# Attention scores of a two-group hybrid layer: matmuls of 64 rows in pairs, or of 128 rows with zero-filled keys

## What was changed

The keys are stored twice, each copy with zeros in the other group's 64 rows, and a score matmul takes all 128 rows of the queries. GpSimd fills the zeros ahead of the products that write the keys, and writes a key block in two products of 64 rows. The second copy lies where the short FFN weights go, so their load moves from ahead of the attention stage to behind its last score matmul.

```diff
@@ Schedule.attention
             credit = min(credit, 8.0)
             fill()
+        self.put("ldshort", s, 2)
         while pending:
@@ Schedule.build
             self.unit(s, ("U", 3, 1), 0)
-            self.put("ldshort", s, 2)
@@ build_program
-        kT = view(16, 4)
+        kT = [view(16, 4), view(60, 4)]
@@ pool_program, short
                 if which == 2:
                     w.wait_ge(*after("dn", (s, 1, 0, NT - 1, 1)))
+                    w.wait_ge(*after("sc", (s, 255)))
@@ pool_program
                     pool.memset(Vt[:, :, 64:128], 1.0).then_inc(*tick("ones", s))
+                    w.wait_ge(*after("ones", s))
+                    pool.memset(kT[0][64:128, :], 0.0).then_inc(*tick("zeros", (s, 0)))
+                    w.wait_ge(*after("zeros", (s, 0)))
+                    pool.memset(kT[1][0:64, :], 0.0).then_inc(*tick("zeros", s))
                 elif kind == "mx":
...
-                    out = kT[:, b * 512:b * 512 + 512] if c == 0 else qT[:, c - 1, b * 512:b * 512 + 512]
...
-                    pool.tensor_tensor(out=out, in0=dd, in1=rs_, op=ALU.mult).then_inc(*tick("qk", (s, b, c)))
+                    if c == 0:
+                        w.wait_ge(*after("zeros", s))
+                        if b:
+                            w.wait_ge(*after("qk", (s, b - 1, 4)))
+                        pool.tensor_tensor(out=kT[0][0:64, b * 512:b * 512 + 512], in0=dd[0:64, :], in1=rs_[0:64, :], op=ALU.mult) \
+                            .then_inc(*tick("qk", (s, b, "low")))
+                        w.wait_ge(*after("qk", (s, b, "low")))
+                        pool.tensor_tensor(out=kT[1][64:128, b * 512:b * 512 + 512], in0=dd[64:128, :], in1=rs_[64:128, :], op=ALU.mult) \
+                            .then_inc(*tick("qk", (s, b, c)))
+                    else:
+                        w.wait_ge(*after("qk", (s, b, c - 1)))
+                        pool.tensor_tensor(out=qT[:, c - 1, b * 512:b * 512 + 512], in0=dd, in1=rs_, op=ALU.mult) \
+                            .then_inc(*tick("qk", (s, b, c)))
@@ tensor_program, scores
                     w.wait_ge(*after("qk", (s, 3, 4)))
+                    w.wait_ge(*after("zeros", s))
                 for h in range(2):
                     bk = (n % 2) * 2 + h
                     take(bk, ("exp", (s, n)))
-                    ins = pe.matmul(bank(bk), lhsT=kT[64 * h:64 * h + 64, kc * 128:(kc + 1) * 128],
-                                    rhs=qT[64 * h:64 * h + 64, c, qb * 512:qb * 512 + 512], start=True, stop=True)
+                    ins = pe.matmul(bank(bk), lhsT=kT[h][:, kc * 128:(kc + 1) * 128], rhs=qT[:, c, qb * 512:qb * 512 + 512],
+                                    start=True, stop=True)
```

## What the kernel has to compute

```python
def gqa_attention(q, k, v, q_norm, k_norm):          # 8 query heads, 2 key heads, head size 64, seq 2048
    q = rms_norm(q.reshape(b, s, N_Q_HEADS, HEAD_DIM), q_norm)
    k = rms_norm(k.reshape(b, s, N_KV_HEADS, HEAD_DIM), k_norm)
    q = apply_axial_rope(q, tables)
    k = apply_axial_rope(k, tables)
    scores = jnp.einsum('bqhgd,bkhd->bhgqk', q_blk, k).astype(jnp.float32) * scale
    p = jax.nn.softmax(scores, axis=-1).astype(v.dtype)
    return jnp.einsum('bhgqk,bkhd->bqhgd', p, v)

def reference(x, ...):
    x = x + 0.5 * swiglu(rms_norm(x, ffn1_norm), ...)
    u = rms_norm(x, mix_norm) @ w_in
    f_out = fourier_mixer(u[..., :o0], fnet_w, fnet_b)
    a_out = gqa_attention(u[..., o0:o1], u[..., o1:o2], u[..., o2:], q_norm, k_norm)
    x = x + jnp.concatenate([f_out, a_out], axis=-1) @ w_out
    x = x + 0.5 * swiglu(rms_norm(x, ffn2_norm), ...)
    return rms_norm(x, final_norm)
```

## Baseline

| what | before |
|---|---|
| time, median of 3 (lowest to highest) | 2857.51 us (2857.03 to 2858.66) |
| the profiled execution's own time, span of its slowest core | 2858.97 us, 2857.3 us |
| TensorE busy | 2710.2 us, 95% of the span |
| ScalarE busy, VectorE busy, GpSimd busy | 951.5, 1239.2, 183.6 us |
| score matmuls, line 830: count, busy | 1024 of 64x512, 201.2 us |
| value matmuls, line 843: count, busy | 1024 of 128x512, 301.2 us |
| exponentials, line 1111: count, busy, idle before them | 512, 514.1 us, 139.3 us |
| chain that ended last: share of TensorE | 87% |
| chain: line 843, line 830 | 8%, 5% |
| DMA of the short weights, 768 KB: issue to landing, median | 8.5 us |

### Profiler output for the unedited kernel

One profiled execution on the slowest core, in us unless ns is written; L12 is line 12 of the kernel. 1 busy time (PEld: TensorE's weight loads), 2 busy tenths in 40 slices (PEclk: granted clock), 3 DMA queues, 4 the chain that ended last, 5 costly groups with the idle time before them and its releaser, 6 DMA issues.

```text
span 2857.3 us, 38348 instructions; the slowest of 8 cores (2831.2 to 2857.3 us)
## 1 busy us (share of the span) xinstructions
PE 2710.2 (95%) x13048; PEld 1148.2 (40%) x13048; DVE 1239.2 (43%) x1818; ACT 951.5 (33%) x1255; POOL 183.6 (6%) x229
## 2 busy tenths in 40 slices
PE   5999999898999899999998999998989999999997
PEld 2444444442323344444443444444323233444443
DVE  2534344643223644343556343356322247343436
ACT  2211112576878111111232111126767861111113
POOL 1000000220001100000000000003100010000001
PEclk9899999999999999999998999999999999999999
DMA  8211223122120242113434220141121105022202
GB/s 206 38 42 25 45 45 96 36 67 71 42 75 13 40 94 45 21 24 61 104 88 134 44 45 14 31 126 53 25 71 46 71 16 89 1 45 45 45 1 118
DMA packets 45882, 164.24 MB, mean 57 GB/s; under 512 B 14528, under 2 KB 14912, under 8 KB 36736
## 3 DMA queue, kind: packets, MB, share of 16 engines
q0 software_dynamic: 11504, 77.21, 15.3%
q1 hardware_dynamic: 34192, 84.59, 8.4%
HBM read 209.36 MB, written 29.62 MB: 84 GB/s over the span
## 4 chain that ended last, share of the span: by engine, by line
PE 87%; issue 3%; DVE 3%; DMA 3%; ACT 3%; POOL 0%; SPq 0%; DVEq 0%; ACTq 0%; POOLq 0%
PE pp L983 21%; PE pp L960 20%; PE pp L964 20%; PE pp L843 8%; PE pp L830 5%; PE pp L921 3%; PE pp L997 2%; PE pp L856 2%; ACT arena L1111 1%; DMA thin<-den 1%; PE pp L887 1%; PE pp L898 1%; PE pp L818 1%; PE pp L955 1%; DMA xs<-x 1%
## 5 line engine op out<-in xcount | busy, mean ns | idle before, releaser
L1065 ACT ACTIVATE arena<-pp 128x512 f32<-128x512 f32 x352 | 209.8, 596 | 1513.7 <-PE pp L960 1467.2
L983 PE MATMUL pp<-arena 128*128 128x512 bf16 (+1 forms) x2816 | 664.9, 386 | 30.4 <-DVE xs L1276 22.8
L960 PE MATMUL pp<-hm,arena 128*128 128x512 bf16 x2688 | 649.9, 386 | 8.3 <-DMA arena<-ffn_groups 4.8
L964 PE MATMUL pp<-hm,arena 128*128 128x512 bf16 x2688 | 639.7, 381 | 0.0
L1262 DVE TENSOR_TENSOR arena<-pp,arena 128x512 bf16<-128x512 f32 x336 | 232.5, 692 | 903.3 <-PE pp L964 883.3
L1111 ACT ACTIVATE arena<-pp 128x1024 bf16<-128x1024 f32 x512 | 514.1, 1026 | 139.3 <-PE pp L830 96.0
L1276 DVE SCALAR_TENSOR_TENSOR xs<-pp,xs 128x512 f32<-128x512 f32 x768 | 504.9, 688 | 117.2 <-PE pp L983 74.0
L983 PEld LDWEIGHTS pp<-arena 128*128 128x128 bf16 (+1 forms) x2816 | 273.5, 98 | 405.5 <-issue 104.6
L960 PEld LDWEIGHTS pp<-hm,arena 128*128 128x128 bf16 x2688 | 264.1, 99 | 333.5 <-issue 28.9
L964 PEld LDWEIGHTS pp<-hm,arena 128*128 128x128 bf16 x2688 | 264.8, 99 | 323.1 <-issue 10.5
L843 PE MATMUL pp<-arena 128*128 128x512 bf16 x1024 | 301.2, 386 | 0.6 <-ACT arena L1111 0.6
(11 more groups left out here) (89 smaller groups left out, 1134.1 us busy)
## 6 DMA issues: line engine op xcount, KB each, us to landing
arena<-ffn_groups POOLq DMA_DIRECT2D x60, 1024.0 KB, 16.8
xs<-x SPq DMA_DIRECT2D x32, 512.0 KB, 10.2
y<-xs SPq DMA_DIRECT2D x32, 512.0 KB, 2.9
park<-xs SPq DMA_DIRECT2D x24, 512.0 KB, 2.9
xs<-park SPq DMA_DIRECT2D x24, 512.0 KB, 6.9
xs<-csmat SPq DMA_DIRECT2D x4, 2048.0 KB, 14.9
arena<-den SPq DMA_DIRECT2D x64, 128.0 KB, 2.9
xs<-rope SPq DMA_DIRECT2D x8, 512.0 KB, 4.6
```

Source lines behind the costliest of these rows:

```text
L960: ins = pe.matmul(bank(q), lhsT=wg[:, d, ci * 128:(ci + 1) * 128], rhs=rhs(d), start=(d == 0), stop=(d == 7))
L964: ins = pe.matmul(bank(q + 1), lhsT=wu[:, d, ci * 128:(ci + 1) * 128], rhs=rhs(d), start=(d == 0), stop=(d == 7))
L983: ins = pe.matmul(bank(b), lhsT=ab[lo:128, ci, cols], rhs=wd[lo:128, ci, dh * 512:(dh + 1) * 512], start=(ci == 0), stop=(ci == n_c - 1))
L1065: act.activation(out=out, in_=bank(k % 2 * 2, 64 if half else 128), func=AF.Silu).then_inc(*tick("silu", tag[1:]))
```

## A guess before measuring

TensorE was taken to bound the attention stage. To 2857.5 us the forecast added 2 for the score pairs, 2 for the late sums and 0 for GpSimd's work, giving 2861.5 us, range 2855 to 2870 us.

## On the chip

Change in run time: +0.48%.

The changed kernel takes 2871.93 us (median; the lowest run 2870.13) against 2858.66 us before, measured in the same way: ratio 1.0048, 95% interval 1.0028 to 1.0068, some 13 us slower. Some executions were disturbed (one of five after, two of five before); the ratios and the medians of the experiments leave them out, and without them the two medians here are 2871.1 and 2857.5 us.

A forecast was written before the change was run, and what follows sets the result against it.

The forecast's parts named there:

- no change within 0.2%: Whole kernel: the time stays within 0.2% of before, chance 0.58; slower by more 0.35, faster by more 0.07.
- Both large places of loss: Attention stage, about +2 us over 512 pairs; last softmax sums behind it, +3 us in two sequences less what banks cover.
- A third, put at nothing: GpSimd: the zeros and four extra products of a sequence cost 0, as it waits through most of the projection stage.
- The price of a pair: Attention stage, TensorE: a pair of score matmuls costs 0.427 us before and 0.432 us after.
- this price was taken for all 512 pairs: Attention stage: +0.005 us for each of 512 score pairs, about +2 us.
- ScalarE's slack: Attention stage: scores ready 0.2 us later hide behind the idle time ahead of ScalarE's exponentials.
- the late sums: Behind attention: sums through DRAM meet the moved load and come near 943 us, +1.5 us a sequence, +3 in two.
- the zeros and the extra products on GpSimd: Projection stage: GpSimd waits through most of it, so this work costs 0.
- The weights come in time: Behind attention: the load starts near 934 us, takes about 8.5 us, well before first use at 957 us.
- The way to the slower side: Behind attention: sums, three transfers each held up in turn, come 5 us late a sequence, giving 2869.5 us.

## Looking back

### Why the prediction missed, and on which side

The forecast was 2861.5 us, with no change within 0.2% as the likeliest case. The kernel became 13 us slower (2871.93 against 2858.66 us, ratio 1.0048, interval 1.0028 to 1.0068) and lies just outside the range of 2855 to 2870. Both large places of loss had been named; both were put too low, and they add up. A third, put at nothing, cost 0.7 us.

**The main cause: two losses of the same size.** The change moved the load of the short FFN weights to behind the last score matmul, amid the last softmax sums. That costs 6.3 us: the stretch from the last score matmul to the next FFN's first gate matmul grew from 23.3 and 22.9 us (the two sequences) to 26.3 and 26.2, and with the load moved alone to 26.5 and 26.1. The score matmuls of 128 rows cost 6.3 us in the attention steps: with them alone, that sum appears in full and the stretch behind attention keeps 23.5 and 23.0 us. Together with 0.7 us ahead of attention, where the first score matmul waits for GpSimd, this makes 13.3 us.

**The price of a pair, right where TensorE is full.** The forecast said that two matmuls of 64 rows side by side cost 0.427 us, hardly less than two of 128 rows with 0.432, because the way to half rows and back costs what the overlap gains. In 380 steps with wide matmuls between the pairs, the median step went from 1.291 to 1.295 us. In the trace before, a full matmul ahead of a half-row pair holds TensorE for 0.31 us instead of 0.216, and the pair keeps the next one off for 0.32. The Trainium skill, in TensorEngine Tiling (Array Packing), section Tiling Modes, says that a change of tiling mode drains TensorE; the trace agrees with that. The same page's "Up to 2×" for 64 rows, in its section Overview, is not seen in this kernel, where nearly every pair stands between full matmuls.

**The step that failed first: this price was taken for all 512 pairs, and later scores were said to hide behind ScalarE's slack.** That gave +2 us; it measured +6.3, of which the 380 steps make 1.8. ScalarE has slack on average, but little in the 54 steps with two value matmuls or nothing between the pairs, where its exponentials run back to back. The scores must make a round trip, from the end of one exponential through the next scores on the same banks to the end of their exponential. It had 0.12 us to spare in two steps (1.71 against 1.83 us) and grew by 0.2. So two steps went from 1.83 to 1.91 us, and the 54 steps lost 2.7 us. In 24 more steps the pair follows a Fourier matmul of one row or one column, and they lost 1.8 us. 14 of them end with a matmul of one row, and each of these lost 0.1 us. This is the timeline of the kernel before, at such a step:

```profile
715.05 0.38 PE L887 MATMUL pp<-xs 128*128 128x512 bf16 x1
715.36 0.39 PE L890 MATMUL pp<-alt_sb,a 1*128 1x512 bf16 x1
715.68 0.39 PE L830 MATMUL pp<-arena 64*128 64x512 bf16 x2
716.00 0.61 PE L843 MATMUL pp<-arena 128*128 128x512 bf16 x2
```

and of the changed one:

```profile
720.21 0.38 PE L908 MATMUL pp<-xs 128*128 128x512 bf16 x1
720.52 0.39 PE L911 MATMUL pp<-alt_sb,a 1*128 1x512 bf16 x1
720.84 0.60 PE L851 MATMUL pp<-arena 128*128 128x512 bf16 x2
721.28 0.59 PE L864 MATMUL pp<-arena 128*128 128x512 bf16 x2
```

The matmul of one row takes its 0.32 us in both. Behind it the half-row pair costs 0.32 us and the wide pair 0.44: here the old form had a real gain.

**The step that failed second: the late sums were sized at 1.5 us a sequence, 2 us in all; they measured 3.0 and 3.3.** The forecast held the transfer that brings the sums back to the chip until the load was through, near 943 us. The trace shows two others held, those of 2 KB that write the sums to DRAM. From the second one's issue to the start of the transfer back it was 4.3 us instead of 1.2. Their data moved at 939.54 and 939.95 us, as the 768 KB part of the load ended, while its other two parts ran until about 942 us. The transfer back was not held; it took 1.96 us, against 2.12 before. VectorE went on at 942.73 us, near the forecast 943, but by luck: the last scores of that core came 1.9 us earlier than in the trace before, so the delay is 3.0 us and not 1.1. VectorE waited 6.84 us instead of 3.90, and next to none of it was covered, as VectorE is busy for 14.9 of the 15.4 us from there to the FFN. When the changed kernel's load waited for the sums, the stretch was back at 23.4 and 23.0 us. The Trainium skill, in DMA: Bandwidth & Descriptors, section Queues, rings and completion order, says that a DMA engine takes turns between its queues by the packet. Turns of that kind do not keep a 2 KB transfer short here: it took 4.3 us next to the load. What held it is not shown.

**A small step that failed: the zeros and the extra products on GpSimd were put at nothing.** They are off the path through the projection stage, but the first score matmul waits for the last product. The last 20 matmuls ahead of it take 5.85 and 5.50 us instead of 5.50 and 5.15 in every kernel that has the zeros and split products, also with score matmuls of 64 rows. Whether the zeros, the products or the added waits between them do it was not separated.

**What held.** The weights come in time: even loaded 7 us later than in the change they made nobody wait. The way to the slower side that the forecast named, late sums, did occur, but explains only half of the 13 us; it was to cost 5 us a sequence with three transfers held, and cost 3 with two.

### What to carry to other kernels

Price a pair of matmuls by the distance of starts in each kind of step, not by busy time and not by the commonest step alone: 54 steps bound by ScalarE carried more of the loss here than 380 bound by TensorE. When a buffer is reused and a load has to move, look at which small round trips through DRAM it now meets; a load held back until the sums were home cost nothing, while started 7 us earlier it cost 3 us a sequence. In this kernel half-row matmuls in pairs gained next to nothing between full-row matmuls, and filling their rows with zeros gained nothing either. Where whole times differ by less than their intervals, laying two traces on one another matmul by matmul can still find 0.35 us.

### What the runs showed of the hardware

Score matmuls of 64 rows on the two halves of the array start 0.003 us apart and end together, but the pair takes 0.427 us of TensorE's time between full-row matmuls, where a pair of 128 rows takes 0.432. Behind a matmul of one row it is 0.32 against 0.44 us. Two transfers of 2 KB were through 1.2 us after the second one's issue when alone, and 4.3 to 4.5 us after it beside a load of 1.1 MB in all (768, 256 and 128 KB); the transfer of 4 KB that followed while the last two parts still ran was not slowed (1.96 us against 2.12). Back to back, exponentials of 128x1024 on ScalarE end every 0.917 us, though each shows 1.02 us or more.
